# A forgetting-attention stage on eight cores: two heads in row halves of TensorE, diagonals made by VectorE, squares ahead of exponentials

### Which function is being tuned?

```python
q = rmsnorm(q, g_q); k = rmsnorm(k, g_k)          # 16 heads of 64
s = q @ k.T * scale + c[t, None] - c[None, s]      # c: running sum of log f
s = where(causal, s, -inf)
o = softmax(s) @ v
h = h + o @ w_out
```

### What does the change do?

Both heads of a pair stay in their own 64 partitions: the split parts lose the copies to the other half (four q copies become one, four q subtractions one, two k copies one, two k subtractions one), and a score is three 64-row matmuls (high x high, high x low, low x high) in place of two 128-row ones. Blocks are ordered by query block (1, 0), heads alternate. Masks are 64-row matmuls against identity or a swapped identity. Diagonals move from ScalarE (four activations) to VectorE (two multiplications after both maxima), and one 384-column matmul per bank adds them last. On ScalarE the squares of the pair after next stand ahead of both exponentials; before, they stood between them. The max pass is no longer split by the queries' matmuls.

```diff
             def k_low(i):
                 pool.wait_ge(lo_pool, AHEAD + max(i - 1, 0))
-                for e in range(2):
-                    own, other = slice(HD * e, HD * e + HD), slice(HD - HD * e, P - HD * e)
-                    pool.wait_ge(k_hi_ready, 2 * i + e + 1)
-                    if e:
-                        pool.wait_ge(k_lo_ready, 2 * i + 1)
-                    G.tensor_tensor(k_hl[other, i % 2, e, :], c_n[own, 0:T], k_hl[own, i % 2, e, :].bitcast(F32),
-                                    ALU.subtract).then_inc(k_lo_ready, 1)
+                pool.wait_ge(k_hi_ready, i + 1)
+                G.tensor_tensor(k_hl[:, i % 2, 1, :], c_n[:, 0:T], k_hl[:, i % 2, 0, :].bitcast(F32),
+                                ALU.subtract).then_inc(k_lo_ready, 1)
             k_low(0)
-            pool.wait_ge(k_lo_ready, 2)
+            pool.wait_ge(k_lo_ready, 1)
             for i in range(PAIRS):
                 if i + 1 < PAIRS:
                     k_low(i + 1)
-                    pool.wait_ge(k_lo_ready, 2 * i + 4)
+                    pool.wait_ge(k_lo_ready, i + 2)
                 low(i + AHEAD)
             low(OA0 + 3)
             low(UA0)
...
                 act.wait_ge(qk_summed, i + 1)
                 rstd(ps[:, 1024:1024 + T + W], c_y[:], c_sq[:], qk_rstd)
-            def max_diag(i, n):
-                e = HEAD_ORDER[n]
-                act.wait_ge(max_found, 2 * i + n + 1)
-                A(diag[:, i % 2, e, 0:OWN], ident[:, 0:OWN], ACT.Copy, scale=neg_max[:, i % 2, e, 0:1])
-                A(diag[:, i % 2, e, OWN:W], ident, ACT.Copy, scale=neg_max[:, i % 2, e, 1:2]).then_inc(diag_ready, 1)
-
             def qk_high(i):
                 act.wait_ge(qk_normed, i + 1)
                 if i >= 2:
                     act.wait_ge(scored, 2 * (i - 1))
-                for e in range(2):
-                    own, other = slice(HD * e, HD * e + HD), slice(HD - HD * e, P - HD * e)
-                    A(k_hl[own, i % 2, e, :], c_n[own, 0:T], ACT.Copy).then_inc(k_hi_ready, 1)
-                if i:
-                    max_diag(i - 1, 0)
-                for e in range(2):
-                    own, other = slice(HD * e, HD * e + HD), slice(HD - HD * e, P - HD * e)
-                    A(q_hh[own, i % 2, e, :], c_n[own, T:T + W], ACT.Copy).then_inc(q_hi_ready, 1)
-                    A(q_hh[other, i % 2, e, :], c_n[own, T:T + W], ACT.Copy).then_inc(q_hi_ready, 1)
+                A(k_hl[:, i % 2, 0, :], c_n[:, 0:T], ACT.Copy).then_inc(k_hi_ready, 1)
+                A(q_hl[:, i % 2, 0, :], c_n[:, T:T + W], ACT.Copy).then_inc(q_hi_ready, 1)
             def exps(i, n):
-                e = HEAD_ORDER[n]
+                b = BLOCK_ORDER[n]
                 act.wait_ge(scored, 2 * i + n + 1)
                 if i:
...
                     act.wait_ge(consts_ready, 5)
                     act.wait_ge(bias_row_stored, 16)
-                for kb in range(TB):
+                for kb, e in ((kb, e) for kb in (2 * b, 2 * b + 1) for e in HEAD_ORDER):
                     first = 0 if kb < TB - 1 else OWN
-                    src = bank(4 + 2 * e + kb // 2, W * (kb % 2), W - first)
+                    src = bank(4 + 2 * e + kb // 2, W * (kb % 2) + first, W - first)
                     ins = A(p_t[:, e, W * kb + first:W * kb + W], src, ACT.Exp,
                             bias=negc_t[:, kb, 2 * i + e:2 * i + e + 1])
                 ins.then_inc(probs_ready, 1)
...
                 high(i + AHEAD)
                 if i + 1 < PAIRS:
                     qk_high(i + 1)
-                else:
-                    max_diag(i, 0)
-                max_diag(i, 1)
                 if i:
                     o_high(i - 1)
-                exps(i, 0)
                 if i + 2 < PAIRS:
                     qk_square(i + 2)
+                exps(i, 0)
                 exps(i, 1)
             high(OA0 + 3)
             high(UA0)
...
             def qk_norm(i):
                 if i:
-                    dve.wait_ge(k_lo_ready, 2 * i)
-                    dve.wait_ge(q_lo_ready, 4 * i)
+                    dve.wait_ge(k_lo_ready, i)
+                    dve.wait_ge(q_lo_ready, i)
                 V.scalar_tensor_tensor(out=c_n[:, 0:T], in0=c_raw[:, 0:T], scalar=half_gains[:, G_KA:G_KA + 1],
                                        in1=c_y[:, 0:T], op0=ALU.mult, op1=ALU.mult)
                 V.scalar_tensor_tensor(out=c_n[:, T:T + W], in0=c_raw[:, T:T + W], scalar=half_gains[:, G_QA:G_QA + 1],
                                        in1=c_y[:, T:T + W], op0=ALU.mult, op1=ALU.mult).then_inc(qk_normed, 1)
             def q_low(i):
-                for e in range(2):
-                    own, other = slice(HD * e, HD * e + HD), slice(HD - HD * e, P - HD * e)
-                    dve.wait_ge(q_hi_ready, 4 * i + 2 * e + 2)
-                    for half in (own, other):
-                        V.tensor_tensor(q_ll[half, i % 2, e, :], c_n[own, T:T + W], q_hh[own, i % 2, e, :].bitcast(F32),
-                                        ALU.subtract).then_inc(q_lo_ready, 1)
+                dve.wait_ge(q_hi_ready, i + 1)
+                V.tensor_tensor(q_hl[:, i % 2, 1, :], c_n[:, T:T + W], q_hl[:, i % 2, 0, :].bitcast(F32),
+                                ALU.subtract).then_inc(q_lo_ready, 1)
             def maxima(i):
                 dve.wait_ge(bias_landed, 16 * (i + 1))
-                for n, e in enumerate(HEAD_ORDER):
+                for n, b in enumerate(BLOCK_ORDER):
                     dve.wait_ge(max_scored, 2 * i + n + 1)
-                    for block, keys_n in enumerate((3 * P, T)):
-                        s = bank(4 + 2 * e + block, 0, keys_n)
+                    keys_n = T if b else 3 * P
+                    for e in HEAD_ORDER:
+                        s = bank(4 + 2 * e + b, 0, keys_n)
                         ins = V.tensor_tensor_reduce(out=s, in0=s, in1=bias[:, i % 2, e, 0:keys_n], scale=-1.0, scalar=-4 * MASK_NEG,
-                                                     op0=ALU.add, op1=ALU.min, accum_out=neg_max[:, i % 2, e, block:block + 1])
+                                                     op0=ALU.add, op1=ALU.min, accum_out=neg_max[:, i % 2, e, b:b + 1])
                     ins.then_inc(max_found, 1)
+
+                for n, b in enumerate(BLOCK_ORDER):
+                    c = slice(OWN, W) if b else slice(0, OWN)
+                    size = c.stop - c.start
+                    dve.wait_ge(max_found, 2 * i + n + 1)
+                    ins = V.tensor_tensor(diag[:, i % 2, :, c], ident[:, None, 0:size].to_broadcast([P, 2, size]),
+                                          neg_max[:, i % 2, :, b:b + 1].to_broadcast([P, 2, size]), ALU.mult)
+                ins.then_inc(diag_ready, 1)
             def probs_sum(i):
...
                     ins = mm(bank(3, 0, W), blk_r[:], part[:, T:T + W], start=n == 0, stop=n == 1)
                 ins.then_inc(qk_summed, 1)
-            def max_scores(i, blocks=MAX_BLOCKS):
-
-                pe.wait_ge(k_lo_ready, 2 * i + 2)
-                pe.wait_ge(q_hi_ready, 4 * i + 4)
+            def to_half(e, half):
+
+                return (ident_r if e == half else swap_r)[HD * e:HD * e + HD, :]
+
+            def max_scores(i, blocks=BLOCK_ORDER):
+
+                pe.wait_ge(k_hi_ready, i + 1)
+                pe.wait_ge(q_hi_ready, i + 1)
                 if i == 0:
                     pe.wait_ge(v_stored, 3 * TB)
                     pe.wait_ge(consts_ready, 4)
-                for e, n in blocks:
-                    if i and e == 0 and n == 0:
+                for b in blocks:
+                    if i and b == 0:
                         pe.wait_ge(o_ready, i)
-                    keys_n = 3 * P if n == 0 else T
-                    dst = bank(4 + 2 * e + n, 0, keys_n)
-                    mm(dst, q_hh[:, i % 2, e, OWN * n:OWN * n + P], k_hl[:, i % 2, e, 0:keys_n], start=True, stop=False)
-                    ins = mm(bank(4 + 2 * e + n, keys_n - P, P), ident_r[:], mask_n[n], start=False, stop=True)
-                    if n == e:
-
-                        ins.then_inc(max_scored, 1)
+                    keys_n = T if b else 3 * P
+                    for e in HEAD_ORDER:
+                        own = slice(HD * e, HD * e + HD)
+                        mm(bank(4 + 2 * e + b, 0, keys_n), q_hl[own, i % 2, 0, OWN * b:OWN * b + P], k_hl[own, i % 2, 0, 0:keys_n],
+                           start=True, stop=False)
+                    for half in range(b + 1):
+                        for e in HEAD_ORDER:
+                            own = slice(HD * e, HD * e + HD)
+                            n = P if b and half == 0 else HD
+                            ins = mm(bank(4 + 2 * e + b, keys_n - n, n), to_half(e, half), mask_q[own, 0:n], start=False, stop=half == b)
+                    ins.then_inc(max_scored, 1)
             def scores(i):
-                pe.wait_ge(q_lo_ready, 4 * i + 4)
-                for n, e in enumerate(HEAD_ORDER):
```

(65 more changed lines are left out.)

### What did one profiled run look like?

How to read it: one execution, slowest core, us unless ns; L and a number is a source line. 1 busy time by engine, 2 the same in 40 slices (tenths; PEclk the granted TensorE clock), 3 DMA queues, 4 the chain that set the end, 5 groups by cost and what they waited for, 6 DMA issues and landing times.

```text
span 460.9 us, 7252 instructions; the slowest of 8 cores (456.5 to 460.9 us)
## 1 busy us (share of the span) xinstructions
PE 440.0 (95%) x2878; PEld 366.8 (80%) x2878; DVE 296.3 (64%) x457; ACT 236.1 (51%) x403; POOL 171.1 (37%) x97
## 2 busy tenths in 40 slices
PE   4699999999999999998899999999999999999996
PEld 3679898888888899998899999999999775433331
DVE  2779756889988969789799976655464345211100
ACT  3854556787687757347686767453542135110000
POOL 0212333033123303023499999868685300000000
PEclk9799999999999999999999999999999999999999
DMA  7995472426440340269986766767985999999994
GB/s 143 327 316 196 139 234 88 137 53 154 139 134 20 123 137 14 82 217 299 338 294 235 263 223 239 261 203 252 292 337 205 303 331 336 346 345 349 336 340 164
DMA packets 18289, 103.01 MB, mean 224 GB/s; under 512 B 2208, under 2 KB 4656, under 8 KB 6992
## 3 DMA queue, kind: packets, MB, share of 16 engines
q1 hardware_dynamic: 18224, 102.53, 67.0%
q10 hardware_dynamic: 32, 0.02, 0.0%
HBM read 102.23 MB, written 0.31 MB: 223 GB/s over the span
## 4 chain that ended last, share of the span: by engine, by line
PE 68%; DVE 12%; DMA 9%; ACT 8%; issue 3%; SPq 0%; POOL 0%; DVEq 0%
PE ps L1355 23%; PE ps L1356 10%; DMA raw<-tiles 9%; PE ps L1540 8%; ACT p_t L661 3%; PE ps L1263 3%; PE ps L1264 2%; PE ps L1265 2%; PE ps L1612 2%; DVE den L980 1%; ACT k_hl L638 1%; DVE q_ll L952 1%; PE ps L1247 1%; PE ps L1248 1%; PE ps L1249 1%
## 5 line engine op out<-in xcount | busy, mean ns | idle before, releaser
L483 POOL TENSOR_TENSOR w_lo<-raw,w_hi 128x768 fp32r<-128x768 f32 (+2 forms) x47 | 119.2, 2539 | 76.2 <-ACT w_hi L559 75.6
L559 ACT ACTIVATE w_hi<-raw 128x2048 fp32r<-128x2048 f32 x47 | 89.5, 1910 | 36.7 <-PE ps L1356 32.0
L832 DVE TENSOR_TENSOR w_lo<-raw,w_hi 128x1280 fp32r<-128x1280 f32 (+2 forms) x47 | 85.0, 1811 | 28.0 <-ACT w_hi L559 28.0
L1355 PE MATMUL ps<-xg_hl,w_hi 128*128 128x384 f32 x256 | 74.6, 364 | 2.7 <-DVE w_lo L832 1.8
L1355 PE MATMUL ps<-r_hl,w_hi 128*128 128x384 f32 x256 | 74.3, 364 | 0.0
L1356 PE MATMUL ps<-r_hl,w_lo 128*128 128x192 f32 x256 | 64.4, 252 | 0.0
L1356 PE MATMUL ps<-xg_hl,w_lo 128*128 128x192 f32 x256 | 64.3, 251 | 0.0
L503 POOL TENSOR_TENSOR k_hl<-c_n,k_hl 64x512 fp32r<-64x512 f32 x16 | 20.6, 1288 | 86.2 <-ACT k_hl L638 84.6
L1355 PEld LDWEIGHTS ps<-xg_hl,w_hi 128*128 128x128 f32 x256 | 48.0, 188 | 3.7 <-DVE w_lo L832 2.3
L1356 PEld LDWEIGHTS ps<-r_hl,w_lo 128*128 128x128 f32 x256 | 48.9, 191 | 0.0
L1356 PEld LDWEIGHTS ps<-xg_hl,w_lo 128*128 128x128 f32 x256 | 48.9, 191 | 0.0
(11 more groups left out here) (244 smaller groups left out, 925.4 us busy)
## 6 DMA issues: line engine op xcount, KB each, us to landing
raw<-tiles SPq DMA_DIRECT2D x88, 1024.0 KB, 10.9
bias<-c_rows SPq DMA_DIRECT2D x8, 512.0 KB, 7.7
x_in<-x SPq DMA_DIRECT2D x2, 512.0 KB, 9.3
x_in<-x SPq DMA_DIRECT2D x1, 768.0 KB, 12.6
h<-x SPq DMA_DIRECT2D x1, 768.0 KB, 16.4
hk<-ext SPq DMA_DIRECT2D x2, 384.0 KB, 10.0
raw<-tiles SPq DMA_DIRECT2D x2, 256.0 KB, 10.7
ctemp<-consts SPq DMA_DIRECT2D x1, 480.0 KB, 10.1
```

Of the source, the lines that this page charges most:

```text
L483: G.tensor_tensor(w_lo[split_slot(t)][:, c], raw[raw_slot(t)][:, c], w_hi[split_slot(t)][:, c].bitcast(F32), ALU.subtract).then_inc(lo_poo ...
L559: A(w_hi[split_slot(t)][:], raw[raw_slot(t)][:], ACT.Copy).then_inc(w_hi_ready, 1)
L832: V.tensor_tensor(w_lo[split_slot(t)][:, c], raw[raw_slot(t)][:, c], w_hi[split_slot(t)][:, c].bitcast(F32), ALU.subtract).then_inc(lo_dve, 1)
L1355: mm(dst, st_hi, mv, start=start, stop=False)
```

### How long did it take before?

| | before |
|---|---|
| Time, median of 2 runs | 462.18 us (461.86 to 462.5) |
| Profiled execution: time; span of the slowest core | 462.65; 460.9 us |
| Busy TensorE, VectorE, ScalarE, GpSimd | 440.0, 296.3, 236.1, 171.1 us |
| Chain that ended last, shares | PE 68%, DVE 12%, DMA 9%, ACT 8%, issue 3% |

### What did the forecast say?

The prediction took a circle of waits through VectorE and ScalarE to bound middle turns, and TensorE the last pairs. From 462.2 us it added 5.7 for six turns and took off 2 for the last pairs: 466 us, range 457 to 473.

### Did it help?

Run time went up by 0.88%.

| | before | after |
|---|---|---|
| Time, median (runs) | 461.89 us (10) | 465.93 us (11) |
| Ratio, 95% interval | 1 | 1.0088 (1.007 to 1.0106) |
| Profiled execution: time; span of the slowest core | 462.65; 460.9 us | 465.70; 463.9 us |
| Busy TensorE, VectorE, ScalarE, GpSimd | 440.0, 296.3, 236.1, 171.1 us | 439.1, 294.3, 212.2, 160.8 us |
| Chain, shares: PE, DVE, ACT, issue | 68, 12, 8, 3% | 61, 19, 4, 5% |

The kernel is slower by 0.9%, a small loss but clear of its interval. ScalarE and GpSimd lost 24 and 10 us of busy time, and the chain moved from TensorE and ScalarE to VectorE.

The account below looks back on a forecast made before the run.

Parts of the forecast that it names:

- The circle through VectorE and ScalarE: Middle turn: waits run norm, maxima, copy, exponentials, sums, output, norm; TensorE's savings count only if this circle gets shorter.
- Without a hold a turn changes by -0.25 us: Turn without the stall: last exponential later by about 0.5 us, 0.75 credited behind it, so -0.25 us.
- The 0.75 us credited behind the exponentials: Behind the exponentials: low part of q shrinks from 1.50 to about 0.4 us, denominators' matmuls bound the reciprocal; 0.75 credited.
- GpSimd's subtraction holds the products 1.2 us: VectorE's diagonal products: GpSimd's 1.55 us weight subtraction starts about where they do and holds them about 1.2 us.
- +0.95 us in each of six turns, 5.7 us: Turns that have squares: with the stall on top of -0.25 us, each of six grows 0.95 us, 5.7 us in all.
- The last pairs return 1 us each: Last pairs, without squares, bound by TensorE: overlapping row halves may return 1 us in each of two, a guess.
- The rival, slower by over 2%: Scores: row halves do not overlap, six matmuls replace four, last pairs lose, stall in every turn; 474 us, chance 0.22.

### Why the total was right and two of its terms were not

A turn is the time from VectorE's norm for one pair of heads to its norm for the next, and the copy is VectorE's copy of a later pair's keys and queries out of PSUM. The main cause of the measured outcome: VectorE's two diagonal products, which now stand in front of the copy that squares and exponentials wait for, are held by GpSimd's weight subtraction. They took 2.01 us in a middle turn, and 0.62 us once GpSimd was made to start behind them, with which alone the kernel went from 465.93 (beside 461.89 of the kernel before) to 459.75 us (beside 461.53). The second half of the cause is the new order on ScalarE, where both groups of exponentials stand behind the squares: with the products held as before and only the squares put back between the groups, the kernel took 462.44 us (beside 461.53). With the diagonals back on ScalarE and all else of the change kept it took 454.98 us (beside 461.53). So the rest of the change, row halves and single splits together, was a gain that this one placement more than gave back.

The prediction was 466 us, and the median is 465.93. Its steps, one by one, in short:

- The circle through VectorE and ScalarE sets the turn, not TensorE: borne out for the changed kernel's middle turns. TensorE idled 1.9 of 16.59 us there, and waited for the diagonals and for the copy. From the end of the last exponential to the end of the turn it took 6.48 us, and 6.47 both with GpSimd behind the diagonals and with the diagonals on ScalarE, so the turn followed the exponentials. Two things were missed. The circle was said to run through maxima and copy in the kernel before, too; there the chain of waits ran from the norm through ScalarE's roundings and diagonals (124.32 to 128.60) to the exponentials. And the first turn of the kernel before was bound by TensorE, busy in all of its 16.80 us.
- Without a hold a turn changes by -0.25 us: close. With GpSimd behind the diagonals the turn was 15.66 us, 0.09 under the kernel before, with 0.45 us of hold still in it on the copy's last sum. The 0.75 us credited behind the exponentials came out at 0.66 (7.14 us before, 6.48 after).
- GpSimd's subtraction holds the products 1.2 us, as one k subtraction fewer lets it start earlier: right in mechanism, near in size, 1.39 us. GpSimd began 2.59 us into the turn where it had begun 4.02 in, at 127.80, and the products at 127.83. The Trainium skill's page "SBUF — State Buffer", section "Who interferes with whom", states that a VectorE instruction with two SBUF inputs contends with a GpSimd instruction that reads SBUF, and that the order of issue decides who blocks. The trace agrees: GpSimd came first, and the products were over only after its end at 129.35. With GpSimd behind the diagonals, two copies that read PSUM ran under its work and kept their 0.68 and 0.54 us.
- +0.95 us in each of six turns, 5.7 us: missed by its count. A middle turn grew by 0.83 (15.76 to 16.59), but there are four such turns. The first came out 0.19 us shorter: the kernel before was full on TensorE there, and the products now began 0.96 us behind GpSimd's start, where it is 0.03 in a middle turn, and took only 1.09 us. The sixth, with 17.82 of 19.34 us TensorE-busy, was only 0.32 longer. Measured 3.46 us on core 2, whose clock was undisturbed.
- The last pairs return 1 us each: missed. From the last norm to the stage's end it was 29.64 us against 29.76, 0.12 returned. TensorE's busy time there fell from 29.64 to 28.26 us, but it now stood idle for 1.38 us. There, too, products were held (2.02 us at 181.15 on the slowest core). With the diagonals on ScalarE the same stretch was 28.73 us, so about half of what I guessed was there to be had.
- Nothing in the prediction priced TensorE's clock. On the slowest core of the profiled execution two turns took 17.37 us instead of 16.59, 0.78 each, with half clock in part of them (shown below); its stage was 4.92 us longer than on the same core before, where core 2's was 3.34 longer.

So 5.7 - 2 = +3.7 was forecast; 3.46 - 0.12 = +3.34 came on core 2, 4.92 on the slowest core, and +4.04 in the medians. An overcounted loss (by 2.24 us) and an overcounted return (by 1.88) nearly cancelled, and the half clock on some cores came on top: that the median lies within 0.1 us of the forecast is luck. The rival, slower by over 2% because the row halves do not overlap, fails on its condition: the 24 score matmuls of a pair start within 1.56 us (109.84 to 111.40), 65 ns each, where 128-row ones had followed each other in 110 ns (starts at 126.58, 126.69 and 126.80 in the trace of before). The Trainium skill's page "TensorEngine Tiling (Array Packing)", section "Tiling Modes", says that different tiles can load weights and multiply in parallel; the trace agrees, with the two heads' mask matmuls, 0.30 us long, starting 0.01 us apart.

```profile
109.84 1.73 PE L1322 MATMUL ps<-q_hl,k_hl 64*128 64x192 f32 x24
...
111.40 0.30 PE L1327 MATMUL ps<-masks_r,ident_r 64*128 64x256 f32 x1
...
111.41 0.30 PE L1327 MATMUL ps<-masks_r 64*128 64x256 f32 x1
...
112.52 0.96 PE L1335 MATMUL ps<-diag,ones_r 128*128 128x384 f32 x4 [0.78 <-DVE diag L948]
...
114.07 0.73 PE L1233 MATMUL ps<-xn_hl,w_hi 128*128 128x512 f32 x1 [0.59 <-DVE c_raw L905]
```

This timeline of TensorE in the changed kernel also shows the loss as it reaches TensorE: 0.78 us of waiting for the diagonals, then 0.59 for the copy.

### What carries over to other kernels?

Before you move work to VectorE, look at what GpSimd does at that moment: here two operations with both inputs in SBUF took 2.01 us in place of 0.62, as they ended only after GpSimd's, and in a circle of waits each of the four middle turns grew by 0.83 us. Taking work off one engine moves another's work in time (here one GpSimd subtraction fewer put the next one, 1.43 us earlier in the turn, right under the new products), so check the moment and not only the length. And the order of two jobs on an engine had no fixed price here: squares ahead of exponentials cost 0.69 us in a middle turn while their input was late and gained 0.18 when it was early.

### What did the hardware show beyond that?

A held operation does not appear as idle time in the timeline or in the busy sums: it is recorded as long (2.01 us for 0.62 us of work, with VectorE counted as busy). The chain of waits shows 1.52 us of it as "issue", without a releaser. Only the timelines of both engines side by side show why.

TensorE's clock fell to its lower level in some turns. By stage, of the slowest core of the changed kernel (busy us of PE, PEld, DVE, ACT and POOL, each with its count; then PEclk, DMA share, GB/s):

```profile
91.25:107.84 16.59, 14.71 (x108) 11.65 (x108) 14.54 (x28) 9.14 (x17) 2.84 (x2) 1.00 0.41 112
...
107.84:125.21 17.37, 16.00 (x108) 12.86 (x108) 14.55 (x28) 9.24 (x17) 2.84 (x2) 0.90 0.39 122
...
114.00:117.50 3.50, 3.43 (x8) 2.77 (x9) 2.53 (x3) 3.47 (x10) 0.00 (x0) 0.52 0.31 42
```

In the second of these turns TensorE waited 0.78 and 0.59 us around the diagonals, as in the first, which kept 1.00; behind the waits, from 114.07 on, 512-column matmuls came every 0.43 us instead of 0.23, a granted clock of 0.52 from 114.00 to 117.50, the lower of the two levels (1.2 of 2.4 GHz) for nearly all of it. That turn took 0.78 us more than the first. Over the middle turns (91 to 160 us) cores 0 and 4 had 0.95 on average and the others 1.00; on cores 1 and 3 it was the sixth turn that fell, to 0.92, and took 20.61 us instead of 19.34. With only the squares put back, one core had such a turn (17.33 us instead of 15.90). In the kernel before, and in the three runs with GpSimd behind the diagonals or the diagonals on ScalarE, all eight had 1.00 over the middle turns. Why the same waits cost the clock in one turn and not in the next was not tried.
